# Causal mask of the attention: added by TensorE products, or in SBUF copies of the bias that GpSimd makes

## The chip, the cores and the metric

The kernel runs on one core of one Trainium2 chip. The metric is the device time of one execution in microseconds (us). A core has TensorE (matrix products, with a separate loader of weights), VectorE, ScalarE and GpSimd, and SyncE, whose queue (SP) issues most transfers here. In the profile they are PE and PEld, DVE, ACT, POOL and SP.

## The reference

The program computes two small models one after the other; only the attention of the first one matters here. It has 528 tokens (16 learned ones and 512), 16 heads of 64 and a forgetting term c, a running sum over the tokens.

```
for q0 in range(0, lp, Q_BLOCK):
    end = q0 + Q_BLOCK
    s = einsum('bhqd,bhkd->bhqk', q[:, :, q0:end], k[:, :, :end]) * scale
    s = s + c[:, :, q0:end, None] - c[:, :, None, :end]
    mask = arange(end)[None, :] <= arange(q0, end)[:, None]
    s = where(mask, s, -inf)
    p = softmax(s, axis=-1)
    outs.append(einsum('bhqk,bhkd->bhqd', p, v[:, :, :end]))
```

c of the query drops out of the softmax, so the kernel only adds the keys' term, the forget bias.

## The kernel before, in words

Each part of the models is a stage of its own, written as one instruction list per engine with semaphores between them, and a barrier between stages. All work is hand-ordered; nothing is planned by a compiler.

The attention stage works on eight pairs of heads. A pair's queries are taken in four steps of 128 (step s is query block i = s mod 4 of pair t = s // 4); the 16 learned tokens are the first 16 columns of all tensors, and their own queries are handled beside step i = 0 by small instructions. Step i looks at 16 + 128 (i + 1) keys, so at 144, 272, 400 or 528.

TensorE's order is: for each step, the scores of the next step (`score`), one half of a unit of the next pair's weight products (`chunk`, 24 products of 264 columns, line 1078), the transposes of this step's probabilities (`turn`, line 1129), the second half of the unit, at the pair's end the transposes of the values (`turn_values`), and the weighing of the values (`weigh`, lines 1169 to 1177). The last pair has no chunks, as there is no next pair. Weight products are made in three parts from split operands (high and low parts, which ScalarE and VectorE make, `split_hi` line 1210 and `split_lo` line 1313).

In `score`, line 1098 makes the scores of both heads into two regions of PSUM. Line 1102 then adds the mask to the 128 columns of the diagonal block by a product of an identity with a triangle of -1e30 (`ident_r` and `causal_r`, copies that ScalarE makes at the stage's start, lines 1271 and 1272). In a step with 528 keys a PSUM bank ends at column 512, so scores and masks are made for 512 keys and then for the last 16. The scores of the learned tokens' own queries get their mask in the same manner (line 1116).

VectorE's `stabilise` (line 1323) adds the forget bias to the scores, writes the logits to SBUF and takes the row maximum, one instruction a head; line 1333 makes the shift. ScalarE's `exponentiate` (line 1230) follows, then VectorE's `normalise` (lines 1344 and 1348). `stabilise` runs one step ahead of the weighing. ScalarE empties each chunk (`empty`, line 1219), copies the transposed probabilities (`keep_turned`, lines 1243 and 1246) and the values (`keep_values`), and applies the gate's sigmoid once a pair (line 1223). `finish` (line 1365) multiplies the output by the gate.

The forget bias is computed once, stored to memory and read back broadcast over the 128 partitions, two rows a pair, by transfers on SP's queue (`bias`, line 1033). `at.bias` has two buffers of two heads; the transfer for pair t waits until all of pair t - 2 is masked. GpSimd does nothing in this stage.

Of the kernel before, what the change touches and what calls it, by code (L numbers as in the profile page):

```python
# [13 lines left out]
FP32R = mybir.dt.float32r  # L14
ALU = mybir.AluOpType
# [3 lines left out]
P = 128  # L19
# [3 lines left out]
META = 16  # L23
T1 = SEQ + META
# [14 lines left out]
HD = 64  # L39
QB = 128  # L40
# [943 lines left out]
def attention_stage(nc, m, d, following):  # L984
# [6 lines left out]
    at = m.attend  # L991
    PAIRS, NQ, HALF = HEADS1 // 2, SEQ // QB, S1.width
    STEPS = PAIRS * NQ
    LAST, SMALL = NQ - 1, 2 * QB
    queries = lambda i: slice(META + i * QB, META + (i + 1) * QB)
    keys_of = lambda i: META + (i + 1) * QB
    qT, kT, gate = [[at.heads[:, 3 * b + k, :] for b in range(2)] for k in range(3)]
    vT = at.heads[:, 6, :]
    v = [at.values[:, b, :].rearrange("p (n f) -> p n f", f=P) for b in range(2)]
    logits = lambda s, hh: at.logits[:, 2 * (s % 2) + hh, :]  # L1000
# [7 lines left out]
    turns = lambda s, hh: 2 + (2 + 2 * NQ) * (s // NQ) + 2 * (s % NQ) + hh  # L1008
    value_turns = lambda t: (2 + 2 * NQ) * t
    rest_turn = lambda t: value_turns(t + 1) + (t + 1 < PAIRS)  # L1010
    ident_r, causal_r = at.marks[:, 0:P], at.marks[:, P:2 * P]
    soft, low, c = [at.forget[0:HEADS1, k, :] for k in range(3)]
    forget_bias = m.col("kv_f_b", 0, HEADS1)
    with stage(nc, "attend", "loaded0", "loaded1", "loaded2", "loaded3", "forget_loaded", "bias0", "bias1", "c_stored",
               "preloaded", "forget_hi", "forget_lo", "marked", "w_hi", "w_lo", "forget_psum",
               "soft_own", "soft_ready", "low_own", "c_ready", "chunk_psum", "chunk_out", "scored", "masked", "shift_ready",
               "masked0", "shift0_ready", "exp0_done", "total0_ready", "prob0_ready",
               "exp_done", "total_ready", "prob_ready", "turned", "turn_out", "weighed", "out_done", "gate_ready", "out_hi",
# [1 line left out]
        @block.sync  # L1020
        def _(sp):
            def load(n):
                if n >= 4:
                    sp.wait_ge(s_["w_lo"], n - 3)
                sp.dma_start(m.raw[:, n % 4, :], d["attn_w"][n // 4][:, n % 4 * KT * P:(n % 4 + 1) * KT * P]).then_inc(
                    s_[f"loaded{n % 4}"], 16)

            def bias(t):
                if t >= 2:
                    sp.wait_ge(s_["masked"], 2 * NQ * (t - 1))  # L1030
                    sp.wait_ge(s_["masked0"], 2 * (t - 1))
                for hh in range(2):
                    sp.dma_start(at.bias[:, 2 * (t % 2) + hh, :], m.c_dram[2 * t + hh:2 * t + hh + 1, :].broadcast_to(
                        [P, T1])).then_inc(s_[f"bias{t % 2}"], 16)

            sp.dma_start(at.forget_raw[:, :], d["forget_w"]).then_inc(s_["forget_loaded"], 16)
            for n in range(4):
                sp.sem_inc(s_[f"loaded{n}"], 16)
            sp.wait_ge(s_["c_ready"], 1)
            sp.dma_start(m.c_dram, c).then_inc(s_["c_stored"], 16)  # L1040
            sp.wait_ge(s_["c_stored"], 16)
            bias(0)
            bias(1)
            for n in range(4, 4 * PAIRS):
                load(n)
                if n % 4 == 1 and n >= 12:
                    bias(n // 4 - 1)
            bias(PAIRS - 1)
            for slot, source in enumerate(following):
                sp.wait_ge(s_["w_lo"], 4 * PAIRS + slot - 3)  # L1050
                sp.dma_start(m.raw[:, slot, 0:source.shape[1]], source).then_inc(s_["preloaded"], 16)
            sp.wait_ge(s_["preloaded"], 16 * len(following))

        @block.tensor
        def _(pe):
# [26 lines left out]
            def score(s):  # L1082
                t, i = s // NQ, s % NQ
                j, nk = t % 2, keys_of(i)
                if i == 0:
                    pe.wait_ge(s_["chunk_out"], 8 * t + 4)
                if s:
                    pe.wait_ge(s_["masked"], 2 * s)
                if i == 1:
                    pe.wait_ge(s_["masked0"], 2 * t + 2)  # L1090
                if i == 0:
                    score0(t)
                for a, b in ((0, min(nk, 512)), (512, nk)):
                    if b <= a:
                        continue
                    for hh in range(2):
                        lo = 64 * hh
                        nc.tensor.matmul(scores[hh][:, a:b], qT[j][lo:lo + HD, queries(i)], kT[j][lo:lo + HD, a:b],
                                         start=True, stop=False)
                    hidden = slice(max(a, META + i * QB), b)  # L1100
                    for hh in range(2):
                        last = nc.tensor.matmul(scores[hh][:, hidden], ident_r,
                                                causal_r[:, hidden.start - META - i * QB:b - META - i * QB], start=False,
                                                stop=True)
                        if b == nk:
                            last.then_inc(s_["scored"], 1)

# [73 lines left out]
            forget()  # L1181
            pe.wait_ge(s_["soft_own"], 1)
            pe.wait_ge(s_["low_own"], 1)
            pe.wait_ge(s_["marked"], 2)
            for n in range(8):
                chunk(n)
            turn_values(0)
# [1 line left out]
            for s in range(STEPS):  # L1189
                t, i = s // NQ, s % NQ  # L1190
                if s + 1 < STEPS:
                    score(s + 1)
                filler = t + 1 < PAIRS
                if filler:
                    chunk(8 * (t + 1) + 2 * i)
                turn(s, 0)
                turn(s, 1)
                if filler:
                    chunk(8 * (t + 1) + 2 * i + 1)
                if i == LAST:  # L1200
                    turn_values(t + 1)
                weigh(s)

        @block.scalar
        def _(act):
# [62 lines left out]
            act.wait_ge(s_["forget_loaded"], 16)  # L1268
            nc.scalar.copy(at.forget_w.hi[:, :], at.forget_raw[:, :]).then_inc(s_["forget_hi"], 1)
            split_hi(0)  # L1270
            nc.scalar.copy(ident_r, m.ident[:, :]).then_inc(s_["marked"], 1)
            nc.scalar.copy(causal_r, m.causal[:, :]).then_inc(s_["marked"], 1)
            split_hi(1)
            act.wait_ge(s_["forget_psum"], 1)
            own = Own(act, s_["soft_own"])
# [12 lines left out]
            for s in range(STEPS):  # L1288
                t, i = s // NQ, s % NQ
# [20 lines left out]
        def _(dve):  # L1310
# [5 lines left out]
            def stabilise(s):  # L1316
# [3 lines left out]
                    dve.wait_ge(s_[f"bias{t % 2}"], 32 * (t // 2) + 32)  # L1320
                for hh in range(2):
                    dve.wait_ge(s_["scored"], 2 * s + hh + 1)
                    nc.vector.tensor_tensor_reduce(out=logits(s, hh)[:, 0:nk], in0=scores[hh][:, 0:nk], in1=bias(hh)[:, 0:nk],
                                                   scale=1.0, scalar=4.0 * NEG, op0=ALU.add, op1=ALU.max,
                                                   accum_out=peak(s, hh)).then_inc(s_["masked"], 1)
                if i == 0:
# [83 lines left out]
def part_one_memory(nc, m):  # L1410
# [5 lines left out]
    def place(name, shape, dtype=FP32, where=None):  # L1416
        nonlocal at
        t = nc.alloc_sbuf_tensor_at(f"one_{name}", shape, dtype, offset=at if where is None else where)
        if where is None:
            at += -(-math.prod(shape[1:]) // 8) * 32  # L1420
        return t
# [35 lines left out]
    a.forget_w = Split(*[place(f"forget_w_{n}", [P, KT * HEADS1], FP32R, end + 4096 + i * 512)  # L1457
                         for i, n in enumerate(("hi", "lo"))])
    a.forget_raw = place("forget_raw", [P, KT * HEADS1], FP32, end + 4096 + 1024)
    a.marks = place("marks", [P, 2 * P], FP32R, end + 4096 + 1536)  # L1460
    a.rest = place("rest", [P, 2, P], FP32, end + 4096 + 1536 + 1024)
    m.attend = a

# [1536 lines left out]
```

## Time and profile before

| | us |
|---|---|
| median of 3 runs | 3917.16 (3914.45 to 3917.24) |
| the profiled execution, its own time | 3919.3 |
| its span, first to last instruction | 3917.5 |
| TensorE busy | 3652.8 |
| VectorE, ScalarE, GpSimd busy | 2047.2, 1384.8, 40.6 |
| attention stage, first transfer to the next stage's first product | 708.9 to 1056.9 |

A profile is of one execution. The busy time of TensorE is modelled from the starts of its instructions, which overlap, so spacings between starts say more than durations. The granted clock is given as a share of TensorE's full speed.

### The profile page before, as it was taken

The page shows a single profiled execution, that of the slowest core. Times are in us where ns is not written, and L with a number is a line of the kernel's source. Part 1 is how long each engine was busy: PE and PEld are TensorE (multiplying, and loading weights), DVE is VectorE, ACT ScalarE, POOL GpSimd, SP SyncE. Part 2 cuts the span into 40 slices and gives each one's busy share as a digit, 9 for nine tenths or more (in the row PEclk, how much of TensorE's full clock was granted, in tenths as well). Part 3 has the DMA queues.
Part 4 walks back from the last instruction along what each step waited for, and adds up shares of the span by engine and source line. Part 5 has one row for each costly group of instructions (what it writes and reads, how often), then busy time and mean ns, then how long its engine had stood idle before and what let it go on. Part 6 is the DMA issues. An engine that isn't in the chain of part 4 may idle for free. (4 is left out here: it accounts for less than half of the span.)

```text
span 3917.5 us, 61592 instructions
## 1 busy us (share of the span) xinstructions
PE 3652.8 (93%) x26448; PEld 3161.9 (81%) x26448; DVE 2047.2 (52%) x3337; ACT 1384.8 (35%) x2157; POOL 40.6 (1%) x63
## 2 busy tenths in 40 slices
PE   8989999699889996999997889999999997889998
PEld 8989999588789996888875668888888875658886
DVE  6747653433376645443357664444443458665443
ACT  6624331455443323322233343223222233343221
POOL 0000000000000000000000000000000000000000
PEclk9999999899899998999997999999999997999999
DMA  4222232122122231333310013333333310013332
GB/s 140 69 87 82 87 92 81 56 71 71 48 72 92 91 90 63 99 96 95 105 58 2 18 61 100 97 91 100 97 96 97 102 58 2 18 54 97 97 92 75
DMA packets 86847, 303.73 MB, mean 78 GB/s; under 512 B 9632, under 2 KB 9760, under 8 KB 86320
## 3 DMA queue, kind: packets, MB, share of 16 engines
q1 hardware_dynamic: 86576, 299.80, 25.1%
q8 instruction: 209, 3.42, 0.4%
q14 instruction: 62, 0.51, 0.0%
HBM read 297.63 MB, written 2.13 MB: 77 GB/s over the span
## 5 line engine op out<-in xcount | busy, mean ns | idle before, releaser
L605 DVE TENSOR_TENSOR two_w_lo<-two_raw,two_w_hi 128x1024 fp32r<-128x1024 f32 (+1 forms) x338 | 405.5, 1200 | 804.2 <-ACT two_w_hi L596 801.3
L620 PE MATMUL psum<-two_x_hi,two_w_hi 128*128 128x512 f32 x1808 | 707.0, 391 | 27.9 <-DVE two_w_lo L605 27.9
L620 PE MATMUL psum<-two_x_lo,two_w_hi 128*128 128x512 f32 x1808 | 704.4, 390 | 0.0
L620 PE MATMUL psum<-two_x_hi,two_w_lo 128*128 128x512 f32 x1808 | 704.4, 390 | 0.0
L596 ACT CAST two_w_hi<-two_raw 128x1024 fp32r<-128x1024 f32 (+1 forms) x338 | 346.3, 1026 | 843.2 <-PE psum L620 838.4
L1522 PE MATMUL psum<-one_x_hi,one_w_hi 128*128 128x264 f32 x1408 | 401.6, 285 | 23.1 <-DVE one_x_lo L1666 21.1
L620 PEld LDWEIGHTS psum<-two_x_hi,two_w_hi 128*128 128x128 f32 x1808 | 340.0, 188 | 100.6 <-DVE two_w_lo L605 28.7
L1522 PE MATMUL psum<-one_x_lo,one_w_hi 128*128 128x264 f32 x1408 | 400.4, 284 | 0.0
L1522 PE MATMUL psum<-one_x_hi,one_w_lo 128*128 128x264 f32 x1408 | 400.1, 284 | 0.0
L620 PEld LDWEIGHTS psum<-two_x_lo,two_w_hi 128*128 128x128 f32 x1808 | 339.9, 188 | 72.0 <-issue 1.4
L620 PEld LDWEIGHTS psum<-two_x_hi,two_w_lo 128*128 128x128 f32 x1808 | 339.9, 188 | 70.8
L620 PE MATMUL psum<-two_h_hi,two_w_hi 128*128 128x512 f32 x832 | 325.3, 391 | 16.2 <-DVE two_w_lo L605 16.2
L620 PE MATMUL psum<-two_h_lo,two_w_hi 128*128 128x512 f32 x832 | 324.9, 390 | 0.0
L620 PE MATMUL psum<-two_h_hi,two_w_lo 128*128 128x512 f32 x832 | 324.7, 390 | 0.0
L1522 PEld LDWEIGHTS psum<-one_x_hi,one_w_hi 128*128 128x128 f32 x1408 | 266.8, 189 | 24.3 <-issue 21.9
L1522 PEld LDWEIGHTS psum<-one_x_lo,one_w_hi 128*128 128x128 f32 x1408 | 267.0, 190 | 0.0
L1522 PEld LDWEIGHTS psum<-one_x_hi,one_w_lo 128*128 128x128 f32 x1408 | 265.5, 189 | 0.0
L605 DVE TENSOR_TENSOR one_w_lo<-one_raw,one_w_hi 128x1024 fp32r<-128x1024 f32 (+2 forms) x160 | 186.9, 1170 | 145.8 <-ACT one_w_hi L596 144.0
L596 ACT CAST one_w_hi<-one_raw 128x1024 fp32r<-128x1024 f32 (+2 forms) x160 | 160.6, 1006 | 134.8 <-PE psum L1522 131.3
L1522 PE MATMUL psum<-one_h_lo,one_w_hi 128*128 128x264 f32 x704 | 200.5, 285 | 0.0
L1522 PE MATMUL psum<-one_h_hi,one_w_lo 128*128 128x264 f32 x704 | 199.6, 284 | 0.0
L1522 PE MATMUL psum<-one_h_hi,one_w_hi 128*128 128x264 f32 x704 | 199.4, 283 | 0.0
(430 smaller groups left out, 6470.1 us busy)
## 6 DMA issues: line engine op xcount, KB each, us to landing
two_raw<-in_swi_in SPq DMA_DIRECT2D x172, 512.0 KB, 3.6
one_raw<-in_ffn_in SPq DMA_DIRECT2D x88, 512.0 KB, 3.7
two_raw<-in_swi_out SPq DMA_DIRECT2D x64, 448.0 KB, 3.3
two_raw<-in_mix_in SPq DMA_DIRECT2D x54, 512.0 KB, 3.6
one_raw<-in_attn_w SPq DMA_DIRECT2D x32, 512.0 KB, 3.8
two_raw<-in_swi_out SPq DMA_DIRECT2D x32, 512.0 KB, 3.6
one_raw<-in_ffn_out SPq DMA_DIRECT2D x32, 448.0 KB, 3.3
one_raw<-in_lru_w SPq DMA_DIRECT2D x24, 512.0 KB, 3.7
```

The source lines that it names most:

```text
L596: self.nc.scalar.copy(self.m.ws.hi[:, u % self.SLOTS, 0:self.cols(u)], self.m.raw[:, u % self.RAW, 0:self.cols(u)]).then_inc(self.s["w_hi" ...
L605: self.nc.vector.tensor_tensor(self.m.ws.lo[:, u % self.SLOTS, w], self.m.raw[:, u % self.RAW, w], self.m.ws.hi[:, u % self.SLOTS, w].bitc ...
L620: last = self.nc.tensor.matmul(self.m.ps[:, bank, :], a[:, u % self.SLOTS, w], b[:, k0 + k, :], start=(start and k == 0 and q == 0), stop= ...
L1522: last = nc.tensor.matmul(m.ps[:, bank + h, 0:HALF], a[:, u % 3, w], b[:, k0 + k, cols], start=(start and k == 0 and q == 0), stop=(stop a ...
```

## The change

The mask no longer goes through TensorE. GpSimd makes, for each pair, copies of the two rows of forget bias with the triangle added to all four blocks of 128 keys (`hide`). VectorE adds such a copy in place of the plain bias. Once a block has been used as a diagonal block, GpSimd overwrites it in the copy with the plain bias (`show`), so that in the next step it is unmasked. The copies lie in a part of SBUF that another stage uses (`m.convs`), two heads for each of two pairs. The learned tokens' own queries keep the plain bias and their product on TensorE. In a new wait VectorE's `stabilise` waits for the pair's `hide` in step i = 0 and for the last `show` in the others. The bias transfer waits for the shows of pair t - 2 (three a head) and no longer for its last maskings. Identity and triangle copies, their room and their wait on TensorE go.

```diff
-    ident_r, causal_r = at.marks[:, 0:P], at.marks[:, P:2 * P]
+    hidden = lambda t, hh: m.convs[:, 2 * (t % 2) + hh, :]
...
             def bias(t):
                 if t >= 2:
-                    sp.wait_ge(s_["masked"], 2 * NQ * (t - 1))
+                    sp.wait_ge(s_["shown"], 2 * LAST * (t - 1))
                     sp.wait_ge(s_["masked0"], 2 * (t - 1))
...
-                        nc.tensor.matmul(scores[hh][:, a:b], qT[j][lo:lo + HD, queries(i)], kT[j][lo:lo + HD, a:b],
-                                         start=True, stop=False)
-                    hidden = slice(max(a, META + i * QB), b)
-                    for hh in range(2):
-                        last = nc.tensor.matmul(scores[hh][:, hidden], ident_r,
-                                                causal_r[:, hidden.start - META - i * QB:b - META - i * QB], start=False,
-                                                stop=True)
+                        last = nc.tensor.matmul(scores[hh][:, a:b], qT[j][lo:lo + HD, queries(i)], kT[j][lo:lo + HD, a:b],
+                                                start=True, stop=True)
                         if b == nk:
                             last.then_inc(s_["scored"], 1)
...
-            pe.wait_ge(s_["marked"], 2)
...
+        @block.gpsimd
+        def _(pool):
+            blocks = lambda ap: ap[:, META:T1].rearrange("p (n f) -> p n f", f=QB)
+
+            def hide(t):
+
+                pool.wait_ge(s_[f"bias{t % 2}"], 32 * (t // 2) + 32)
+                if t >= 2:
+                    pool.wait_ge(s_["masked"], 2 * NQ * (t - 1))
+                for hh in range(2):
+                    plain = at.bias[:, 2 * (t % 2) + hh, :]
+                    nc.gpsimd.tensor_copy(hidden(t, hh)[:, 0:META], plain[:, 0:META]).then_inc(s_["hidden"], 1)
+                    nc.gpsimd.tensor_tensor(blocks(hidden(t, hh)), blocks(plain),
+                                            m.causal[:, :].unsqueeze(1).broadcast_to([P, NQ, QB]), ALU.add).then_inc(
+                        s_["hidden"], 1)
+
+            def show(s):
+
+                t, i = s // NQ, s % NQ
+                for hh in range(2):
+                    pool.wait_ge(s_["masked"], 2 * s + hh + 1)
+                    if i == 0 and hh == 0:
+                        pool.wait_ge(s_["hidden"], 4 * t + 4)
+                    nc.gpsimd.tensor_copy(hidden(t, hh)[:, queries(i)], at.bias[:, 2 * (t % 2) + hh, queries(i)]).then_inc(
+                        s_["shown"], 1)
+
+            hide(0)
+            for t in range(PAIRS):
+                for i in range(LAST):
+                    show(NQ * t + i)
+                if t + 1 < PAIRS:
+                    hide(t + 1)
...
-            nc.scalar.copy(ident_r, m.ident[:, :]).then_inc(s_["marked"], 1)
-            nc.scalar.copy(causal_r, m.causal[:, :]).then_inc(s_["marked"], 1)
...
                     dve.wait_ge(s_["scored"], 2 * s + hh + 1)
-                    nc.vector.tensor_tensor_reduce(out=logits(s, hh)[:, 0:nk], in0=scores[hh][:, 0:nk], in1=bias(hh)[:, 0:nk],
+                    if i == 0:
+                        dve.wait_ge(s_["hidden"], 4 * t + 2 * hh + 2)
+                    else:
+                        dve.wait_ge(s_["shown"], 2 * (LAST * t + i - 1) + hh + 1)
+                    nc.vector.tensor_tensor_reduce(out=logits(s, hh)[:, 0:nk], in0=scores[hh][:, 0:nk], in1=hidden(t, hh)[:, 0:nk],
...
-    a.marks = place("marks", [P, 2 * P], FP32R, end + 4096 + 1536)
```

## Rows read from the trace of the kernel before

**Rows 1.** The page's busy times: us, share of the span, instructions.
```profile
PE 3652.8 (93%) x26448; PEld 3161.9 (81%) x26448; DVE 2047.2 (52%) x3337; ACT 1384.8 (35%) x2157; POOL 40.6 (1%) x63
```

**Rows 2.** Busy us and count by engine, clock, DMA: a steady pair, the last.
```profile
829.66:868.49 38.83, 38.22 (x328) 33.16 (x328) 14.96 (x59) 21.06 (x54) 0.00 (x0) 1.00 0.22 69
...
1023.89:1056.85 32.96, 21.54 (x137) 13.42 (x137) 10.95 (x39) 14.64 (x35) 0.00 (x0) 0.67 0.00 1
```

**Rows 3.** Waits from 829 to 868 us: who waited for whom, us, times, longest.
```profile
PE psum L1173 <- ACT one_values L1261: 0.6, 1, 0.6
```

**Rows 4.** Timeline of TensorE, a step with 272 keys: start, length, engine, line.
```profile
831.71 0.44 PE L1102 MATMUL psum<-one_marks 128*128 128x128 f32 x2
831.98 0.34 PE L1078 MATMUL psum<-one_x_hi,one_w_hi 128*128 128x264 f32 x1
832.16 0.28 PE L1078 MATMUL psum<-one_x_lo,one_w_hi 128*128 128x264 f32 x1
832.28 0.28 PE L1078 MATMUL psum<-one_x_hi,one_w_lo 128*128 128x264 f32 x1
```

**Rows 5.** Timeline of TensorE, a step with 528 keys.
```profile
849.93 0.43 PE L1102 MATMUL psum<-one_marks 128*128 128x112 f32 x2
850.29 0.40 PE L1098 MATMUL psum<-one_heads 64*128 64x16 f32 x4
850.62 0.39 PE L1102 MATMUL psum<-one_marks 128*128 128x16 f32 x2
...
851.07 0.29 PE L1078 MATMUL psum<-one_x_lo,one_w_hi 128*128 128x264 f32 x1
```

**Rows 6.** Timeline of TensorE behind the transposes of a step.
```profile
835.91 0.39 PE L1078 MATMUL psum<-one_x_hi,one_w_hi 128*128 128x264 f32 x1
...
836.13 0.28 PE L1078 MATMUL psum<-one_x_lo,one_w_hi 128*128 128x264 f32 x1
```

**Rows 7.** Timeline of TensorE, step 0; in brackets idle time and its releaser.
```profile
758.24 0.36 PE L1078 MATMUL psum<-one_x_hi,one_w_hi 128*128 128x264 f32 x1 [0.85 <-ACT one_heads L1219]
```

**Rows 8.** Timeline of ScalarE, exponential of step 29.
```profile
1025.82 1.28 ACT L1230 ACT_TABLE_LOAD   x1
...
1027.22 0.52 ACT L1230 ACTIVATE one_logits<-one_logits,stat 128x272 f32<-128x272 f32 x1
```

**Rows 9.** Timeline of all engines, scores of step 30.
```profile
1030.65 1.71 PE L1098 MATMUL psum<-one_heads 64*128 64x400 f32 x4
...
1032.29 0.69 PE L1102 MATMUL psum<-one_marks 128*128 128x128 f32 x2
...
1033.30 0.57 DVE L1323 CUSTOM_DVE_ANT_0 one_logits<-psum,one_bias 128x400 f32<-128x400 f32 x1
```

**Rows 10.** Timeline of all engines, scores of step 31.
```profile
1039.87 0.67 PE L1102 MATMUL psum<-one_marks 128*128 128x112 f32 x2
1040.48 0.61 PE L1098 MATMUL psum<-one_heads 64*128 64x16 f32 x4
...
1042.07 0.70 DVE L1323 CUSTOM_DVE_ANT_0 one_logits<-psum,one_bias 128x528 f32<-128x528 f32 x1
```

**Rows 11.** GpSimd's groups: busy us, mean ns, idle time before them.
```profile
L2085 POOL TENSOR_TENSOR two_work<-two_y,masks 128x384 f32<-128x384 f32 x16 | 15.7, 1003 | 27.0 <-ACT two_y L2313 27.0
...
L1941 POOL COPY v_first<-two_low 128x1536 f32<-128x1536 f32 x1 | 1.5, 1464 | 515.0 <-POOLq L87 515.0
```

**Rows 12.** Timeline of GpSimd, the first two sums of the run.
```profile
2107.47 2.31 POOL L2091 TENSOR_TENSOR two_ring<-masks,two_high 128x384 f32<-128x384 f32 x2 [54.92 <-SPq L84]
```

**Rows 13.** VectorE's line 2371: ns min/median/max, first and last start.
```profile
L2371 DVE TENSOR_TENSOR two_ring<-two_ring,two_high x8: 544/549/1244, 2107.4 to 3311.8; 128x384 f32<-128x384 f32 x8
```

**Rows 14.** The bias transfers: issue ns, first and last issue, time to landing.
```profile
L1033 SPq DMA_DIRECT2D one_bias<-forget_scratch x16: 338/432/433, 728.2 to 971.0; - x16
...
DMA to landing us min/median/max: 3.6/4.5/5.7
```

**Rows 15.** Timeline of VectorE, the first masking.
```profile
751.59 0.31 DVE L1323 CUSTOM_DVE_ANT_0 one_logits<-psum,one_bias 128x144 f32<-128x144 f32 x1 [6.78 <-PE psum L1102]
```

## The prediction before the run

> **What bounds the kernel now.** I read the page first, to see which engine the kernel hangs on. TensorE is busy for 93% of the span [rows 1]; the stages follow one another with a barrier between them, so time taken from one stage comes off the end. The change touches only the attention stage, some 340 of 3917.5 us. The second view is the busy time by stretch, one per pair of heads. A steady pair (the reader is to compare its length with TensorE's busy time) lasts 38.83 us with TensorE busy for 38.22 of them; the last pair, which has no weight products of a next pair to fill in, lasts 32.96 us with TensorE busy for 21.54 and a mean granted clock of 0.67 [rows 2]. The third view is the waits of a steady pair: TensorE's own waits come to 0.6 us, for the copied values at the pair's end [rows 3]. So a steady pair is bound by the order of TensorE's instructions, and a microsecond taken out of that order is a microsecond gained; the last pair is bound by a chain over all engines, and the first steps of pair 0 by ScalarE, as its wait of 0.85 us shows [rows 7].
>
> **What the mask products cost in a filled step.** Each step has two score products and behind them two mask products (four in a pair's last step, whose 528 keys are split at 512), then the weight products of the next pair. The timeline of one step shows the spacing of starts: first mask product 831.71, first weight product 831.98, second 832.16, third 832.28 [rows 4]. Without masks the weight products follow the scores directly. They don't start where the mask products started and run at once at full pitch: behind another change of operand kind the first weight product starts at 835.91 and the second at 836.13, 0.22 later [rows 6]. I take that for the first weight product behind the scores. Then the second starts at 831.71 + 0.22 = 831.93 instead of 832.16: 0.23 us gained. This holds for the steps with one, two or three key blocks.
>
> In a pair's last step the masks stand at 849.93 and at 850.62, the scores of the last 16 keys at 850.29, and the second weight product at 851.07 [rows 5]. Without masks the 16-key scores come at 849.93, take their 850.62 - 850.29 = 0.33, and the second weight product comes 0.22 behind: 850.48 instead of 851.07, 0.59 us gained.
>
> Which steps count: all whose scores are followed by weight products, steps 2 to 28 (the first step of the last pair is scored within the pair ahead). That is 20 steps at 0.23 and 7 at 0.59: 4.6 + 4.1 = 8.7 us. Steps 0 and 1 I count at nothing. What hides them is ScalarE's run of table loads, value copies and exponentials at the start of the stage: TensorE stops for it at 758.24 after a wait of 0.85 [rows 7], and a TensorE that is earlier only waits longer. If that cover were gone, they would give 2 x 0.23 = 0.5 more.
>
> Bounds: weight products of 264 columns follow each other every 0.12 us [rows 4], so a product of 128 columns is worth at least about half, 0.06. Two give 0.12 a step, four (one of 16 columns each way is shorter, counted as 0.06 too) 0.24: 20 x 0.12 + 7 x 0.24 = 4.1 us at least. At most it is the whole spacing from first mask to first weight product, 0.27 a step over 22 steps, and 0.59 in seven: 10.1 us. I take 8.7, which keeps the change of operand kind where the trace has it.
>
> **The last pair.** Here the chain is scores, mask and maximum on VectorE (two instructions, one a head), shift, exponential on ScalarE, copy of the transposed probabilities, weighing. Step 29: ScalarE begins its exponential at 1027.22, just after a table load that began at 1025.82 and takes 1.28 [rows 8]; it can be 0.1 earlier, no more. Step 30, at half clock: the four records of the scores begin at 1030.65 and the masks at 1032.29; the second VectorE instruction starts at 1033.30 [rows 9]. Without masks it needs the second head's scores, whose last record ends by the listed 1030.65 + 1.71 = 1032.36, so it starts at about 1032.45: 0.85 gained. Step 31: the masks begin at 1039.87, the 16-key scores at 1040.48 with 0.61 in all, and the second VectorE instruction starts at 1042.07 [rows 10]. Without masks the 16-key scores take the masks' place: first head ready at about 1039.87 + 0.61 / 2 = 1040.2, second by 1040.5; the first VectorE instruction (0.70 long, like the second in its row) runs from 1040.25 to 1040.95, where the second starts: 1.1 gained. Together 2.1 us; 1.7 if only the mask products' own spacing is counted, 2.5 if step 29 gains too.
>
> **What GpSimd adds.** Per pair two sums of 128x512 and two copies of 16 columns (hide), then six copies of 128x128 (show). The nearest rows are a sum of 128x384 at 1003 ns, which makes about 1.34 us for 512 columns, and a copy of 1536 columns at 1464 ns, about 0.12 us for 128 columns and up to 0.3 with a fixed part [rows 11]. Hide is then 2 x 1.34 plus two small copies: about 3.1 us. It starts when a pair's third step is masked and is needed two steps on, and a step is 38.83 / 4 = 9.7 us: some 19 us of cover. For pair 0 the bias is read from memory: the transfers are issued from 728.2 on and land 4.5 us later (5.7 at most) [rows 14]; behind the fourth issue at about 729.5 that is 735 at the latest, and the first masking is at 751.59 [rows 15]: 16 us of cover for 3.1. A show runs within 0.6 us of its masking, and the next step's masking is 7 to 10 us on (4 in pair 0): hidden. The bias transfers of later pairs now wait for six shows instead of eight maskings, which come a step earlier; nothing on SP's queue behind them is later. VectorE's new wait stands ahead of the masking and behind it are shift, split and normalising, which all need this masking or have the slack of a step.
>
> VectorE and GpSimd do get in each other's way: a VectorE sum with both operands in SBUF takes 549 ns as a rule and up to 1244 next to a pair of GpSimd sums that took 2.31 us [rows 12, 13]. In the filled steps VectorE is idle more than half of the time [rows 2], so one such delay of at most 3 us a pair is lost in its waits for TensorE. In the last pair a show copy can hold the shift by at most 0.3 in three steps, 0.9 us; the masking itself has one operand in PSUM, and I take 0.
> The Trainium skill (SBUF — State Buffer, Who interferes with whom) has it that GpSimd and VectorE share one pair of ports as an exclusive lock, and that a VectorE instruction with two SBUF inputs blocks against a GpSimd one that reads SBUF. The trace agrees, by the 549 and 1244 ns above; by the rule every split, and not the masking, can be held, and if all of it came onto the path of the last pair, the sum would lose the 0.9 us.
>
> Also gone are two casts of the identity and the triangle on ScalarE at the start of the stage; TensorE waits there for the forget gate's chain, so I take 0.
>
> **Sum.** 8.7 + 2.1 = 10.8 us. The profiled execution took 3919.3 with a span of 3917.5; 10.8 less is 3908.5 for its like. The median of the runs is 3917.16, 2.1 below it, and from the median the forecast is 3906.4.
>
> **Rivals.**
> First, the gain is swallowed: the spacing of the masks is mostly the wait for the change of operand kind, and only the streaming is saved. That speaks for the lower bound: 4.1 + 2.1 = 6.2, time 3911.0, within 0.2%. Against it: 0.22 is what another such change costs, and the step has 0.27 ahead of the first weight product besides.
> Second, slower: hide(0) comes late. GpSimd has done no sum before in this kernel; if its first one had to load code for longer than the cover, VectorE would wait at the first masking, and TensorE with it. It decides from 16 - 3 = 13 us of loading on; it eats the whole gain at 13 + 10.8 = 24 and is slower by 0.2% at 32; at 35 us the time is 3917.2 - 10.8 + 22 = 3928. Against it: the first two GpSimd sums of the run took 2.31 us together [rows 12], 0.3 above two of 1003 ns, and they were the first sums of that kernel too.
> The Trainium skill (GPSIMD Engine Reference, Instruction dispatch) puts about 6 us on the first call of freshly loaded code; by it the load stays inside the cover.
> Third, a larger gain: the last pair's half clock. The clock falls in the middle of that pair and 0.67 is its mean [rows 2]. If TensorE kept the full clock there, two thirds of 32.96 us, 22 us, would run its 65% of TensorE work in half the time: 7 us more, 3899. Against it: the change takes work from TensorE and leaves its waits.
>
> **How the numbers follow.** Forecast 0.72, swallowed 0.19, slower 0.04, full clock 0.05. The forecast's own bounds are 10.1 + 2.5 = 12.6 and 4.1 + 1.7 = 5.8 us; the runs of before lie 2.8 us apart. That leads to 3902 to 3911, which takes in the edge of the first rival. 0.2% is 7.8 us, about what a measurement of this kernel can tell from no change, so the line is 3909.3: faster 0.73, the same 0.23, slower 0.04.
>
> **What would show it.** A steady pair of 38.83 - 3 x 0.23 - 0.59 = 37.55 us with TensorE's wait of 0.6 unchanged; a last pair of about 30.8; the second weight product 0.22 behind the start of the first; no TensorE or VectorE wait that names GpSimd. The prediction is wrong if the steady pair stays above 38.2 (the spacing wasn't the masks'), if ScalarE's empties become TensorE's wait, or if VectorE waits on hide.

## The result and the profile after

| | us |
|---|---|
| before, median of 5 runs | 3917.16 (3914.45 to 3919.87) |
| changed, median of 5 runs | 3900.88 (3898.65 to 3904.11) |
| ratio | 0.9961, 95% interval 0.9949 to 0.9973 |
| profiled execution of the changed kernel | 3904.11, span 3902.3 |

The changed kernel is faster by 16.3 us (the interval: 10.6 to 20.0), where 10.8 were forecast; the time lies 1.1 us below the range of 3902 to 3911. Three executions of the changed kernel were profiled in all; the first is shown. The page's busy times answer [rows 1]:

```profile
PE 3639.2 (93%) x26368; PEld 3149.9 (81%) x26368; DVE 2055.4 (53%) x3337; ACT 1385.0 (35%) x2155; POOL 86.0 (2%) x143
```

80 products fewer on TensorE, the ten masks of each of eight pairs, and 13.6 us less busy; 80 instructions and 45 us more on GpSimd. Products overlap, so the lengths of stretches say more than busy time. The windows of a steady pair and of the last pair answer [rows 2] (length, then busy us of TensorE, its weight loader, VectorE, ScalarE, GpSimd, the granted clock, the transfers):

```profile
827.21:864.64 37.43, 36.83 (x318) 32.10 (x318) 16.09 (x59) 21.06 (x54) 5.80 (x10) 1.00 0.22 72
1014.40:1044.72 30.32, 17.95 (x128) 11.43 (x129) 10.85 (x39) 14.64 (x35) 1.18 (x4) 0.73 0.00 1
```

A steady pair is 37.44 us on average (37.43 and 37.45 take turns; before 38.83 and 38.87): 1.41 less. The last pair is 2.64 less. From TensorE's first product of the stage to the first of the next one it is 345.38 us before and 332.99 after, a gain of 12.39: 9.75 up to the last pair (711.47 to 1023.89 before, 711.73 to 1014.40 after) and 2.64 in it. TensorE's wait in a steady pair answers [rows 3] and is unchanged:

```profile
PE psum L1168 <- ACT one_values L1288: 0.6, 1, 0.6
```

The timeline of TensorE in a step with 272 keys answers [rows 4], and that of a step with 528 keys [rows 5]. Line 1098 is the scores, line 1078 the weight products:

```profile
791.15 0.73 PE L1098 MATMUL psum<-one_heads 64*128 64x272 f32 x4
791.81 0.39 PE L1078 MATMUL psum<-one_x_hi,one_w_hi 128*128 128x264 f32 x1
792.04 0.28 PE L1078 MATMUL psum<-one_x_lo,one_w_hi 128*128 128x264 f32 x1
...
808.59 1.26 PE L1098 MATMUL psum<-one_heads 64*128 64x512 f32 x8
809.78 0.39 PE L1078 MATMUL psum<-one_x_hi,one_w_hi 128*128 128x264 f32 x1
810.00 0.29 PE L1078 MATMUL psum<-one_x_lo,one_w_hi 128*128 128x264 f32 x1
```

With 272 keys the second weight product now comes 0.89 us behind the start of the scores. It was 1.11 in the like step before (792.18 to 793.29), so 0.22 is gained. With 528 keys it is 810.00 - 808.59 = 1.41, where it was 2.20 (848.87 to the 851.07 of [rows 5]): 0.79 gained. In step 0 TensorE's wait for ScalarE, 0.85 in [rows 7], is now longer, so what it saved in steps 0 and 1 went into waiting:

```profile
758.40 0.36 PE L1078 MATMUL psum<-one_x_hi,one_w_hi 128*128 128x264 f32 x1 [1.30 <-ACT one_heads L1246]
```

The timeline of all engines in steps 30 and 31 answers [rows 9] and [rows 10]; the two VectorE rows are the second head's maskings:

```profile
1020.43 0.94 PE L1098 MATMUL psum<-one_heads 64*128 64x400 f32 x4
...
1021.91 0.57 DVE L1352 CUSTOM_DVE_ANT_0 one_logits<-psum,one_convs 128x400 f32<-128x400 f32 x1
...
1026.10 2.32 PE L1098 MATMUL psum<-one_heads 64*128 64x512 f32 x8
...
1029.09 0.70 DVE L1352 CUSTOM_DVE_ANT_0 one_logits<-psum,one_convs 128x528 f32<-128x528 f32 x1
```

Step 30's scores take 0.94 us and not the 1.71 of [rows 9]: here the granted clock is still 1.00 (2.4 GHz), and in the profile of before 0.50 (1.2 GHz). Step 31's scores run at 0.50 in both.

GpSimd's groups in the stage (busy us, mean ns, idle time ahead of them and what ended it) answer [rows 11]:

```profile
L1210 POOL TENSOR_TENSOR one_convs<-one_bias,causal 128x512 f32<-128x512 f32 x16 | 21.8, 1364 | 0.0
L1221 POOL COPY one_convs<-one_bias 128x128 f32<-128x128 f32 x48 | 13.8, 295 | 244.7 <-DVE stat L1352 244.2
L1209 POOL COPY one_convs<-one_bias 128x16 f32<-128x16 f32 x16 | 11.1, 692 | 730.8 <-DMA one_bias<-forget_scratch 730.8
```

Its timeline at the first and at the second hide:

```profile
732.90 0.20 POOL L1209 COPY one_convs<-one_bias 128x16 f32<-128x16 f32 x1 [730.78 <-DMA one_bias<-forget_scratch]
733.13 1.29 POOL L1210 TENSOR_TENSOR one_convs<-one_bias,causal 128x512 f32<-128x512 f32 x1
...
764.80 1.19 POOL L1209 COPY one_convs<-one_bias 128x16 f32<-128x16 f32 x1
765.95 1.28 POOL L1210 TENSOR_TENSOR one_convs<-one_bias,causal 128x512 f32<-128x512 f32 x1
```

A sum takes 1.36 us on average (1.34 was estimated), a show 0.30. The first hide is done at about 735.8, and the first masking starts at 751.49: 15.7 us of cover. GpSimd waits for VectorE, and nothing waits for GpSimd: of VectorE's waits at line 1352 the list of waits has this one and 0.2 us of `issue`, which is no engine, and none names GpSimd.

```profile
DVE one_logits L1352 <- PE psum L1098: 22.1, 25, 6.5
```

### The profile page after: what moved, and what is told of

The parts are those of the page before. It is cut to its first block and busy times, and to the rows that moved or that the text cites. A ratio compares the mean times of both kernels' runs of the same rounds, so it can differ in the third digit from the quotient of the medians.

```text
span 3902.3 us, 61579 instructions
## 1 busy us (share of the span) xinstructions
PE 3639.2 (93%) x26368; PEld 3149.9 (81%) x26368; DVE 2055.4 (53%) x3337; ACT 1385.0 (35%) x2155; POOL 86.0 (2%) x143
```

## The experiments

**Repeats.** Both kernels as they are, to see what varies.

> The kernel before, unchanged, profiled once more. Theory A (a part of the gain is only where the half-clock stretches fall): the steady pair is 38.85 us again, but last pair and stages that the change doesn't touch differ from the first profile by up to 2 us each, and the span by up to 4. Theory B (the whole gain belongs to the change): every stage repeats within 0.3 us, the span within 1.

> The changed kernel, unchanged, profiled once more and timed. Theory A: the steady pair is 37.44 again, the last pair and the untouched stages move by up to 2 us each, and the gain in the timed runs lies between 12 and 16 us. Theory B: the untouched stages repeat within 0.3 us and the gain is 15 to 16 us again.

Measured: before 3915.73 in one run, attention stage 346.25. Changed: 3901.86 (3897.49 to 3906.99, 5 runs), ratio 0.9965 [0.9952, 0.9977]; steady pair 37.44, last pair 30.32, stage 332.99. Up to the last pair the stage repeats within 0.2 us (312.42 and 312.25 of before, 302.67 twice of the changed kernel). The last pair of before took 34.01 us the second time, where it was 32.96: up to its last weighing and from there to the next stage the granted clock was 0.50 and 0.73, the first time 0.63 and 0.93. Stages that the change doesn't touch vary more, by up to 3.7 us where theory A had 2: the first one that closes a layer's mixers took 100.1 and 101.2 us in the two profiles of before, 101.0 and 104.7 in those of the changed kernel.

**GpSimd's part alone taken out.** The changed kernel without GpSimd's block and VectorE's waits; VectorE reads the plain bias, so no causal mask is applied.

```diff
-        @block.gpsimd
-        def _(pool):
...
-                    if i == 0:
-                        dve.wait_ge(s_["hidden"], 4 * t + 2 * hh + 2)
-                    else:
-                        dve.wait_ge(s_["shown"], 2 * (LAST * t + i - 1) + hh + 1)
...
-                    nc.vector.tensor_tensor_reduce(out=logits(s, hh)[:, 0:nk], in0=scores[hh][:, 0:nk], in1=hidden(t, hh)[:, 0:nk],
+                    nc.vector.tensor_tensor_reduce(out=logits(s, hh)[:, 0:nk], in0=scores[hh][:, 0:nk], in1=bias(hh)[:, 0:nk],
```

> The changed kernel without GpSimd's copies and without the waits on them: VectorE adds the plain bias, so the scores of the attention are left without a causal mask (only the learned tokens' own queries keep theirs). If GpSimd's work and the waits are hidden, as the prediction has it, steady pair 37.4 us and the same time as the changed kernel within 2 us. If they cost something (VectorE blocked by GpSimd, a late copy), it is faster than the changed kernel by that: 0.9 us if only the last pair's shifts are held, more if steady pairs are.

Measured: 3903.18 (3898.95 to 3906.22), ratio 0.9969 [0.9957, 0.9982]. The windows of the same two stretches:

```profile
826.16:863.59 37.43, 36.82 (x318) 32.10 (x319) 14.91 (x59) 21.05 (x54) 0.00 (x0) 1.00 0.23 72
1013.35:1043.82 30.47, 18.38 (x129) 11.59 (x129) 10.86 (x39) 14.64 (x35) 0.00 (x0) 0.68 0.00 1
```

The steady pair is the same to the hundredth, though VectorE is busy 1.18 us a pair less. So all of GpSimd's work and the delay it puts on VectorE is hidden, as forecast.

**The masks twice.** The kernel before with each mask product issued a second time.

```diff
                     for hh in range(2):
+                        nc.tensor.matmul(scores[hh][:, hidden], ident_r,
+                                         causal_r[:, hidden.start - META - i * QB:b - META - i * QB], start=False,
+                                         stop=False)
                         last = nc.tensor.matmul(scores[hh][:, hidden], ident_r,
```

> The kernel before with each mask product on TensorE made twice (the hidden scores get -2e30 in place of -1e30). It prices the products apart from the change of operand kind, which occurs once either way. Theory A: a pair of mask products is worth its spacing, so the steady pair grows by 3 x 0.22 + 2 x 0.22 = 1.1 us, to 39.95, and the whole by about 9 us. Rival (only the streaming counts, at least 0.06 us a product): 10 products a pair by 0.06, 0.6 us a pair, and the whole by about 5 us. If two products cost as much as the whole spacing of 0.27 and 0.60, the steady pair grows by 1.4.

Measured: 3923.40 (3921.35 to 3932.23), ratio 1.0024 [1.0014, 1.0034]; a steady pair of 39.97 us, 1.12 more, as theory A had it (39.95). The runs are 6.7 us above those of before (interval 5.5 to 13.3), where some 9 were expected. The timeline of a step with 272 keys (lines 1102 and 1105 are the masks):

```profile
792.64 0.33 PE L1102 MATMUL psum<-one_marks 128*128 128x128 f32 x1
792.81 0.28 PE L1105 MATMUL psum<-one_marks 128*128 128x128 f32 x1
792.92 0.28 PE L1102 MATMUL psum<-one_marks 128*128 128x128 f32 x1
793.03 0.27 PE L1105 MATMUL psum<-one_marks 128*128 128x128 f32 x1
793.14 0.34 PE L1078 MATMUL psum<-one_x_hi,one_w_hi 128*128 128x264 f32 x1
```

Behind its like a mask product costs 0.11 us, and the ten of a pair 1.1. That is nearly the 0.12 of a weight product with twice the columns, so half of it (0.06), the forecast's lower bound for a mask, is far below its price. The first of a group costs 0.17. What the changed kernel gains per pair, 1.41, is ten masks at 0.11 and 0.3 besides. In a step with up to 272 keys two masks at 0.11 are all of the 0.22; the 0.3 belong to the 528-key step.

**The order in the 528-key step.** The kernel before, all masks kept, but both groups of scores ahead of both groups of masks.

```diff
                         nc.tensor.matmul(scores[hh][:, a:b], qT[j][lo:lo + HD, queries(i)], kT[j][lo:lo + HD, a:b],
                                          start=True, stop=False)
+                for a, b in ((0, min(nk, 512)), (512, nk)):
+                    if b <= a:
+                        continue
                     hidden = slice(max(a, META + i * QB), b)
```

> The kernel before, all mask products kept; only in a pair's last step the two score products over 16 keys now stand ahead of the first two mask products, so that the step changes between score and mask products once and not three times. The steady pair and the 528-key step tell, not the whole time. Theory A (the 16-key scores are cheap, some 0.13 us for two, and what the forecast booked to them as 0.33 was two further changes of operand kind): the 528-key step is about 0.2 us shorter from its scores to the second weight product (2.20 becomes 2.0) and the steady pair 38.83 becomes about 38.6; the whole kernel 1.5 us shorter, which can't be measured. Theory B (the 16-key scores take 0.33 wherever they stand, as the forecast has it, and the larger gain of the changed kernel came from elsewhere): the step stays at 2.20 and the pair at 38.83.

Measured: 3913.97 (3909.28 to 3915.93), ratio 0.9988 [0.9978, 0.9998]; a steady pair of 38.50, 0.35 less than before. The timeline of the 528-key step, to be laid beside [rows 5]:

```profile
962.50 1.26 PE L1098 MATMUL psum<-one_heads 64*128 64x512 f32 x8
963.69 0.61 PE L1105 MATMUL psum<-one_marks 128*128 128x112 f32 x4
964.15 0.37 PE L1078 MATMUL psum<-one_x_hi,one_w_hi 128*128 128x264 f32 x1
964.36 0.29 PE L1078 MATMUL psum<-one_x_lo,one_w_hi 128*128 128x264 f32 x1
```

From the scores to the second weight product 1.86, not 2.20: 0.34 comes from the order alone, and the four masks are worth the other 0.45 (1.86 - 1.41). The scores of all 528 keys take 963.69 - 962.50 = 1.19, and those of 512 took 1.06 (848.87 to 849.93), so the last 16 keys cost 0.13 where no mask stands between. Theory A is right in kind, and its 0.2 is 0.34.

**The last pair.** First the changed kernel with the mask products kept in the last pair alone (twice, the second time beside the changed kernel). Then both kernels with products that nothing reads: 16 of 264 columns behind the transposes of each of the last pair's first three steps, 12 behind its last weighing.

```diff
-                                                start=True, stop=True)
+                                                start=True, stop=t < PAIRS - 1)
...
+                    if t < PAIRS - 1:
+                        continue
+                    diagonal = slice(max(a, META + i * QB), b)
+                    for hh in range(2):
+                        last = nc.tensor.matmul(scores[hh][:, diagonal], ident_r,
+                                                causal_r[:, diagonal.start - META - i * QB:b - META - i * QB], start=False,
+                                                stop=True)
```

```diff
+            def warm(n):
+                for k in range(n):
+                    nc.tensor.matmul(m.ps[:, 0, 0:HALF], m.ws.hi[:, 0, 0:P], m.xs.hi[:, 0, 0:HALF], start=True, stop=True)
...
                     chunk(8 * (t + 1) + 2 * i + 1)
+                elif i < LAST:
+                    if i == 0:
+                        pe.wait_ge(s_["chunk_out"], 8 * PAIRS)
+                    warm(16)
```

> The changed kernel, but the last pair of heads keeps the mask products on TensorE and the plain bias; pairs 0 to 6 are as changed. Theory A (the gain is some 10 us in the filled steps and 2 to 3 in the last pair): steady pairs stay at 37.44, the last pair is back at about 33 us, and the time is 2 to 3.5 us above the changed kernel's, some 3904. Theory B (the last pair's gain was only the place at which the clock fell, and no work of TensorE's stands on its chain): the last pair stays at 30.3 to 31 with the masks in it, and the time at 3901 to 3902.

> The changed kernel with the mask products kept in the last pair, once more, beside the changed kernel in the same call, since the first time its runs lay 5 us above the changed kernel's while its trace showed 1.6 in the attention stage. Theory A (the trace is right and the rest is what untouched stages vary): 1 to 3 us above the changed kernel. Theory B (the masks of the last pair cost 5 us or more, outside of the profiled execution): 5 to 7 above it again.

> The changed kernel once more, beside the next run. Attention stage 333.0, last pair 30.3, time 3900 to 3902.

> The changed kernel with products of 264 columns that nothing reads: 16 of them behind the transposes of the last pair's first three steps, where TensorE waits for copies and exponentials, and 12 behind its last weighing. Theory A (half clock holds the last pair's chain): granted clock stays near full through the last pair and the next stage's start; the scores of the last pair's steps run at full pitch, and the last pair is 28.5 to 30 us, the time 3897 to 3901. Theory B (the last pair's chain runs over the other engines and a full clock gives it nothing): the pair stays at 30.3 or grows by what the products delay, 3901 to 3905.

> The kernel before with the same extra products (16 in each of the last pair's first three steps, 12 behind the last weighing). Beside the changed kernel with them it gives the worth of the mask products where the clock is full everywhere. Theory A (the last pair's gain in the changed kernel is in part the place at which the clock fell): the last pair is some 1 to 1.5 us longer than that of the changed kernel with the extra products, not 2.6; the difference of the two in the whole is 9.8 + 1 to 1.5, some 11 us. Theory B (the masks cost the last pair 2.6 us whatever the clock): the difference there stays at 2.6, in the whole 12.4.

The windows of the last pair. The changed kernel with the extra products:

```profile
1014.41:1041.15 26.74, 20.76 (x188) 15.71 (x189) 10.95 (x39) 14.65 (x35) 1.19 (x4) 1.00 0.01 2
```

The kernel before with the extra products:

```profile
1024.49:1052.49 28.00, 22.05 (x197) 16.66 (x197) 10.95 (x39) 14.64 (x35) 0.00 (x0) 1.00 0.00 1
```

With the extra products, which fill TensorE's waits (1.94, 2.62 and 2.22 us in the changed kernel's first three steps), the granted clock stays at 1.00, and the pair is shorter although TensorE does more. It is shorter by more than theory A had it (28.5 to 30). The pair from weighing to weighing, in us, from the starts in the timelines:

| | weighing of 28 | of 29 | of 30 | of 31 | next stage | sum |
|---|---|---|---|---|---|---|
| before | 5.19 | 7.11 | 9.34 | 4.80 | 6.52 | 32.96 |
| before, second profile | 5.19 | 7.11 | 9.34 | 5.00 | 7.37 | 34.01 |
| changed | 5.08 | 5.32 | 7.74 | 5.00 | 7.18 | 30.32 |
| changed, third profile | 5.07 | 6.71 | 8.10 | 3.99 | 6.89 | 30.76 |
| changed, without GpSimd's part | 5.08 | 5.32 | 8.11 | 4.99 | 6.97 | 30.47 |
| changed, masks in the last pair | 5.19 | 5.67 | 9.33 | 5.00 | 6.57 | 31.76 |
| before, extra products | 5.44 | 5.58 | 7.11 | 3.34 | 6.53 | 28.00 |
| changed, extra products | 5.20 | 5.32 | 6.33 | 3.34 | 6.55 | 26.74 |

A column names what an interval ends with. Step s + 1 is scored ahead of the weighing of s, so step 30's scores lie in the column of 29 and step 31's in the column of 30. At full clock (the two rows with extra products) the masks cost 0.26 us in the column of 29 and 0.78 in the column of 30. At half clock, rows with the same granted clock of 0.50 give their price. First the column of 29, before and in the changed kernel's third profile, then the column of 30, before and without GpSimd's part:

```profile
1029.08:1036.19 7.11, 5.20 (x24) 2.79 (x25) 3.27 (x12) 2.59 (x9) 0.00 (x0) 0.50 0.00 0
1019.25:1025.96 6.71, 4.75 (x23) 2.35 (x23) 3.27 (x12) 2.60 (x9) 0.59 (x2) 0.50 0.00 1
...
1036.19:1045.53 9.34, 7.25 (x33) 4.37 (x33) 2.95 (x11) 2.59 (x8) 0.00 (x0) 0.50 0.00 0
1023.75:1031.86 8.11, 5.89 (x29) 3.59 (x29) 2.95 (x11) 2.59 (x8) 0.00 (x0) 0.50 0.01 2
```

So the masks are worth 0.40 and 1.23 us there. The 7.74 of the changed kernel's first profile holds 0.37 less than 8.11 for another reason: the first eight products of step 29's weighing still ran at full clock, behind a wait of 2.62 us (0.68 us and not 1.05). With the 0.11 of the column of 28 the masks make 1.7 of the 2.64; the other 0.9 is where the half clock begins and ends. In the column of 29 the changed kernel's first profile still has a clock of 1.00 (5.32). In the last two columns it pays 0.86 back, since its last transposes and part of the last weighing run at half clock, and in the first profile of before no longer; in the second profile of before they do too.

The maskings on VectorE show the same prices. In step 30 the second head's masking starts 2.65 us behind the scores before (1030.65 to 1033.30 in [rows 9]) and 2.24 in the changed kernel's third profile (1020.83 to 1023.07), as it has to follow the first head's, which starts at 1022.57: 0.41 gained. In step 31 it is 4.20 before (1037.87 to 1042.07) and 2.99 in the changed kernel (1026.10 to 1029.09): 1.21 gained.

Measured in time: extra products on the changed kernel 3896.04 (3893.96 to 3901.26), ratio to before 0.9947 [0.9934, 0.9961]; on the kernel before 3912.39 (3909.70 to 3914.37), 0.9985 [0.9976, 0.9994]. The two stages are 329.47 and 340.50 long: 11.03 apart, as theory A had it (9.8 + 1.26). In the whole it expected the same 11 us; the runs are 16.4 apart, of which the next part finds 1.44. The changed kernel with the extra products is the fastest of all, 3.5 us shorter in the stage than without.

Masks in the last pair: 3907.88 and 3906.28, ratios 0.9976 [0.9966, 0.9986] and 0.9972 [0.9963, 0.9981], beside 3899.50 (3898.77 to 3908.11) of the changed kernel the second time (0.9961 [0.9947, 0.9974]), whose stage was 333.56 and last pair 30.76. The last pair took 31.76 and 31.66 us, between the two theories (33, and 30.3 to 31): the masks stand on its chain, but they aren't the whole of its gain. The traces show 1.6 and 1.1 us in the stage, the runs 6 to 7. The rest of the difference isn't in the stage. In both of these profiles the first recurrence is longest of all (109.1 and 109.3 us, 106.3 to 107.3 in the changed kernel's three), a stage whose code is the same. The barrier behind it is 0.36 of that: an instruction transfer stands there in these two profiles and in none of those three. Why the rest is longer is left open.

**Outside of the attention stage.** Comparing the starts of stages in all profiles, two places always differed between the two kernels and by nearly the same amount: the barrier behind part two's first small closing stage, and the end of the kernel. The transfers' view of the last 11 us has one instruction transfer in the kernel before:

```profile
DMA packets 1153, 2.11 MB, mean 183 GB/s; under 512 B 128, under 2 KB 128, under 8 KB 1152
...
q14 instruction: 1, 0.01, 0.2%
```

and none in the changed one:

```profile
DMA packets 1152, 2.10 MB, mean 171 GB/s; under 512 B 128, under 2 KB 128, under 8 KB 1152
```

From the end of the output transfers (3908.67 + 4.97 = 3913.64 in before) to the end of the span it is 3.86 us; in the changed kernel (3894.60 + 4.97 = 3899.57, to 3902.34) it is 2.77. The weight loader's first instruction behind the barrier waits, in before and in the changed kernel:

```profile
2048.67 0.32 PEld L1858 LDWEIGHTS psum<-identity,two_other 8*128 8x128 f32 x4 [3.01 <-issue]
```

```profile
2034.80 0.32 PEld L1886 LDWEIGHTS psum<-identity,two_other 8*128 8x128 f32 x4 [2.66 <-issue]
```

Together 1.09 + 0.35 = 1.44 us. The kernel without GpSimd's part has both transfers and both delays again (3.01 and 3.72). Two more kernels tell which instructions decide: the kernel before with GpSimd's block beside its masks, its results unread; and the same with VectorE's 64 waits on it.

```diff
+        @block.gpsimd
+        def _(pool):
...
+            hide(0)
+            for t in range(PAIRS):
+                for i in range(LAST):
+                    show(NQ * t + i)
+                if t + 1 < PAIRS:
+                    hide(t + 1)
```

```diff
                     dve.wait_ge(s_["scored"], 2 * s + hh + 1)
+                    if i == 0:
+                        dve.wait_ge(s_["hidden"], 4 * t + 2 * hh + 2)
+                    else:
+                        dve.wait_ge(s_["shown"], 2 * (LAST * t + i - 1) + hh + 1)
```

> The kernel before with all its mask products, and beside them GpSimd's sums and copies of the changed kernel, which nobody reads and only the bias transfers wait for. Theory A (about 1.4 us of the gain has nothing to do with the masks: with GpSimd's instructions in it the changed kernel lacks an instruction transfer of 0.01 MB at the end of the first closing stage of part two and one at the kernel's end, which stand in every kernel without them): the attention stage stays at 345 to 346 us, the first of these stages is 3.54 and not 3.89, the time from the last output transfer's end to the end of the span is 2.8 and not 3.9, both transfers are gone there; time 3915 to 3916. Theory B (these places changed for another reason, TensorE's shorter program for one): both stay as before, and the time too.

> The kernel before with its mask products, with GpSimd's sums and copies as in the run ahead and now also VectorE's 64 waits on them; VectorE still reads the plain bias. Theory A (each engine's own program decides where its instruction transfers fall: the 0.35 us of the first closing stage go with GpSimd's instructions, the 1.1 us at the kernel's end with VectorE's added waits): the first closing stage 3.54, the time from the last output transfer's end to the span's end 2.75 and no instruction transfer there, attention 345 to 347, time 3914 to 3916. Theory B (the 1.1 us go with the shorter programs of TensorE and ScalarE): the end stays at 3.86 with its transfer.

Measured: with GpSimd's block 3915.49 (3912.37 to 3920.18), 0.9996 [0.9987, 1.0005]; the weight loader's wait is 2.66 and no transfer stands there, the end stays at 3.86 us with its transfer. So half of that expectation missed: with GpSimd's block only the 0.35 goes. With the waits as well 3913.44 (3909.31 to 3919.32), 0.9990 [0.9981, 1.0000]; the end is 2.76 (3903.84 + 4.97 = 3908.81, to 3911.57), without a transfer:

```profile
DMA packets 1152, 2.10 MB, mean 181 GB/s; under 512 B 128, under 2 KB 128, under 8 KB 1152
```

So the 1.1 us at the end came with the waits added to VectorE's program, with GpSimd's block in place; the waits without that block were not tried. All profiles have 62 transfers on that queue (one has 63), so they moved and did not go; in the kernel with masks in the last pair alone, which gives GpSimd fewer instructions, one came to stand at the barrier behind the first recurrence.

## Why the prediction missed

**Where it held.** The steady pair is bound by TensorE's order: 37.44 us where 37.55 were forecast, with the wait of 0.6 unchanged. A filled step with up to 272 keys gained 0.22 (forecast 0.23), with the second weight product 0.23 behind the first. Steps 0 and 1 gave nothing, GpSimd is hidden, and nobody waits for it. Of the rivals, the late hide is refuted by the cover of 15.7 us. The Trainium skill (GPSIMD Engine Reference, Instruction dispatch) puts about 6 us on a first call of freshly loaded code. No such load shows in this trace: GpSimd's first copy starts at 732.90, 0.05 us behind the landing of its bias, and the first sum took 1.29 us, like the later ones. The swallowed gain is refuted by the 0.22 of each step. The full clock did not come of itself: the last pair's mean rose from 0.67 to 0.73. That this pair came out at 30.32, near the 30.8 forecast, is in part luck: its masks gave 1.7 us where 2.1 were forecast, and 0.9 came from the clock, which the forecast had at nothing.

**The steps that failed.** The first is the 528-key step: "Without masks the 16-key scores come at 849.93, take their 850.62 - 850.29 = 0.33, and the second weight product comes 0.22 behind: 850.48 instead of 851.07, 0.59 us gained." The 0.33 was read from scores that stood between masks. Without masks they follow their like and take 0.13; the order alone gives 0.34, as the reordered kernel shows. The step gains 0.79, and seven such steps are 1.4 us more. What the order saves is argued and not shown. The Trainium skill (TensorEngine Tiling (Array Packing), Key Properties) has it that a change of the tiling mode drains TensorE. Scores use 64 rows and masks and weight products 128, so the reordered kernel has two such changes fewer; its 0.34 fits that, an estimate of 0.17 each if both cost the same, but no run here changes the rows alone.

The second is "The change touches only the attention stage". It also moved instruction transfers away from two barriers outside of it, as the two kernels with GpSimd's block show, and with them went 1.44 us that the sum had at nothing.

The third is step 30 of the last pair: 0.85 was forecast, as if the second head's masking could start when the scores end. It follows the first head's masking, and at half clock the gain is 0.4. Step 31 gave 1.2 where 1.1 was forecast.

**The sum.** Filled part 9.75 (forecast 8.7); last pair 2.64 (forecast 2.1), of which 1.7 are masks (0.11 + 0.40 + 1.23) and 0.9 the place at which the half clock begins and ends; outside of the stage 1.44, for which the forecast had nothing. That makes 13.8 us, inside the interval of 10.6 to 20.0; with the second profile of before it is 14.7. Between 13.8 and the 16.3 of the medians 2.4 us are left. By the 13.8 alone the time would be 3903.3, inside the range, so what put it below 3902 is in these 2.4 us. All runs of the two kernels on record, 76 and 15, have medians that are 16.3 apart again. The stages that neither kernel changes vary by as much and more, and no run here settles it.

**The range.** Its lower end of 3902 rests on a largest gain of 12.6 us, all of it in the stage, and on 2.8 us between the runs of before. The stage's 12.39 lies within the 12.6, though the 528-key step broke its own bound of 0.59; the 1.44 outside of the stage and the 2.4 that stay open do not. The forecast priced the change of operand kind that stays (scores to weight products) and left what the other two (masks to scores and back) cost in the 0.33.

## What to carry to other kernels

The spacing of a small product among others can hold what its neighbours cost it (0.33 us here, and 0.13 behind its like); when they go, price it by its spacing behind its like. Reordering so that like products stand together was worth 0.34 us a step without removing any work. Where the clock changes within a stage, price a change from rows with the same granted clock. Where a stage's tail runs at half clock between waits, products that nobody reads can pay: 3.6 us here in 30.

## What the runs showed that was not expected

- The changed kernel saved 1.4 us far from the change, at two barriers where an instruction transfer had stood: at which barrier one stands changed with the instructions given to GpSimd and to VectorE. The Trainium skill (Runtime: NRT & Kernel Launch, Instruction fetch mechanics) has instructions streamed in blocks during execution, mostly hidden. Here two of 62 transfers went with 0.35 and 1.1 us.
- A GpSimd copy of 16 columns took 0.20 us alone and 1.19 at 764.80, next to VectorE's low parts of the weights (line 1338, from 764.60 for 1.33 us); it is so in all seven later pairs. That is the interference of [rows 13] from the other side, and it cost the kernel nothing.
